# First block of a two-block transformer kernel: reordered ScalarE work in the attention maps' loop, reordered early expert products, subtractions on GpSimd in halves

## The diff under test

POOL's subtraction of a slot becomes two instructions of half the width, with one signal after the second. The scores of the first unit wait for one DVE copy fewer, and the first unit's scores move from bank 4 to 5 (and so on for the others). The early down products that run whole go through `channels_slot`: all hi-weight products first, after `hi_made`, and the `w_lo` products after `split`. Spread g+1 is issued after the down chunk of group g, where it was g+2. The first early up product does its eight products with `act_hi` ahead of its wait for `weighed`. On ACT one evacuation goes ahead of a copy, and in the maps' loop the rounding of a slot goes ahead of the next unit's exponential; the gelu of the bridge row and its weighing on DVE are done inside the early up loop. The diff, cut to its core:

```diff
-SCORES_AT = (4, 5, 0, 4, 5, 4, 2, 5)
+SCORES_AT = (5, 4, 0, 5, 4, 5, 2, 4)
...
             def narrow_lo(name, slots, width):
...
-                    nc.gpsimd.tensor_tensor(used(w_lo[:, k, :], width), used(ring[:, k, :], width),
-                                            used(w_hi[:, k, :].bitcast(F32), width), ALU.subtract).then_inc(s["split"], 1)
+                    for c in (0, 512):
+                        at = slice(c, c + width)
+                        low = nc.gpsimd.tensor_tensor(w_lo[:, k, at], ring[:, k, at], w_hi[:, k, at].bitcast(F32), ALU.subtract)
+                    low.then_inc(s["split"], 1)
             def lo_part(n, k):
...
-                nc.gpsimd.tensor_tensor(w_lo[:, k, :], ring[:, k, :], w_hi[:, k, :].bitcast(F32), ALU.subtract)\
-                    .then_inc(s["split"], 1)
+                for c in (0, 512):
+                    at = slice(c, c + 512)
+                    low = nc.gpsimd.tensor_tensor(w_lo[:, k, at], ring[:, k, at], w_hi[:, k, at].bitcast(F32), ALU.subtract)
+                low.then_inc(s["split"], 1)
...
             in_unit(24)
             pe.wait_ge(s["turned_out_act"], TURN["qk"][1] + 2)
-            pe.wait_ge(s["turned_out_dve"], TURN["qk"][2] + 2)
+            pe.wait_ge(s["turned_out_dve"], TURN["qk"][2] + 1)
             diff_scores(0, 0)
             diff_scores(0, 1)
+            pe.wait_ge(s["turned_out_dve"], TURN["qk"][2] + 2)
             diff_scores(1, 0)
...
             def early_down(k, c0, c1):
                 n = STEP["early_down"] + k
                 if c0 == 0:
-                    wait_slot(pe, n)
                     if k >= 3:
                         pe.wait_ge(s["gelu_done"], k - 2)
                     if k - 3 >= E_FIRST:
                         pe.wait_ge(s["early_weighed"], k - 2 - E_FIRST)
+                    if c1 == KD:
+                        channels_slot(n, bank[:, 4 + k % 3, 0:T], h_t)
+                        return
+                    wait_slot(pe, n)
...
             spread(0)
-            spread(1)
             for g in range(GROUPS):
                 for i in range(CHUNKS):
                     at = g * CHUNKS + i
                     early_down(E_FIRST + at // KD, at % KD, at % KD + 1)
-                if g + 2 < GROUPS:
-                    spread(g + 2)
+                if g + 1 < GROUPS:
+                    spread(g + 1)
...
+            def up_first(n, u):
+                wait_slot(pe, n)
+                pe.wait_ge(s["act_hi_made"], 1)
+                x, w = (lambda t: both(act_t, every, u, slice(t * P, (t + 1) * P))), lambda h: both(w_parts, every, n % NS, slice(h * 512, (h + 1) * 512))
+                for t in range(TT):
+                    for h in range(2):
+                        pe.matmul(bank[:, 2 * t + h, :], x(t)[0], w(h)[0], start=True, stop=False, skip_group_check=True)
+                        pe.matmul(bank[:, 2 * t + h, :], x(t)[0], w(h)[1], start=False, stop=False, skip_group_check=True)
+                pe.wait_ge(s["weighed"], 1)
+                for t in range(TT):
+                    for h in range(2):
+                        mm = pe.matmul(bank[:, 2 * t + h, :], x(t)[1], w(h)[0], start=False, stop=False, skip_group_check=True)
+                mm.then_inc(s["spent"], 1)
...
-                up(n, n % NS, k % U3, k + 1, start=(k == 0))
+                if k == 0:
+                    up_first(n, 0)
+                else:
+                    up(n, n % NS, k % U3, k + 1)
...
             hi_parts(12 + NS)
+            diff_evac(2, 6)
             in_copied(2)
-            diff_evac(2, 6)
...
             diff_exp(0)
             for u in range(8):
+                hi_parts(13 + u + NS)
                 if u + 1 < 8:
                     diff_exp(u + 1)
-                hi_parts(13 + u + NS)
                 act.wait_ge(s["diff_turned"], u + 1)
...
+                if k == 13:
+                    gelu(STEP["bridge"] + 1, 0, 7)
...
             hi_parts(X + 4)
-            gelu(X + 1, 0, 7)
             hi_parts(X + 5)
...
             for k in range(EARLY):
                 lo_part(STEP["early_up"] + k + NS)
                 if k + 3 < EARLY:
                     act_lo(k + 3)
                 if k == 8:
                     trig_arg()
+                if k == EARLY - 2:
+                    weigh(0, 0, STEP["late"] - 2)
...
-            for k in range(3):
-                weigh(k, k, STEP["late"])
+            for k in range(1, 3):
+                weigh(k, k, STEP["late"] - 2 + k)
```

More of the change, by code:

```diff
@@ L1670, in act_hi, with gelu @@
                 nc.scalar.copy(act_t[0][:, k % 3, :], gates[:, k, :]).then_inc(s["act_hi_made"], 1)
+            def gelu(spent, u, at=None):
+                act.wait_ge(s["spent"], spent)
+                nc.scalar.activation(bank[:, 4 + u, T:2 * T], bank[:, 4 + u if at is None else at, 0:T], ACT.Gelu).then_inc(s["gelu_done"], 1)
             act.wait_ge(s["spread_weighed"], GROUPS)
@@ L1682, in _ @@
                     nc.scalar.activation(rope[:, 66:130], rope[:, 66:130], ACT.Sin).then_inc(s["trig_done"], 1)
+                if k == 13:
+                    gelu(STEP["bridge"] + 1, 0, 7)
             X = STEP["late"] - 1
             U3 = 3
-            def gelu(spent, u, at=None):
-                act.wait_ge(s["spent"], spent)
-                nc.scalar.activation(bank[:, 4 + u, T:2 * T], bank[:, 4 + u if at is None else at, 0:T], ACT.Gelu).then_inc(s["gelu_done"], 1)
             hi_parts(X + 4)
-            gelu(X + 1, 0, 7)
             hi_parts(X + 5)
@@ L2501, in _ @@
             for k in range(3):
-                weigh(k, k, STEP["late"])
+                act_lo(k)
+            dve.wait_ge(s["split"], DVE_FIRST)
+            for k in range(EARLY):
+                lo_part(STEP["early_up"] + k + NS)
+                if k + 3 < EARLY:
+                    act_lo(k + 3)
+                if k == 8:
+                    trig_arg()
+                if k == EARLY - 2:
+                    weigh(0, 0, STEP["late"] - 2)
+            for k in range(1, 3):
+                weigh(k, k, STEP["late"] - 2 + k)
             with dve.Fori(1, LATE // U3) as r:
```

## The computation

```python
def one_block(qb):                       # differential attention, 4 heads, 2 query blocks: 8 units
    s = einsum('bqhmd,bkhmd->bhmqk', qb, k) * scale
    p = softmax(s, axis=-1)
    a = p[:, :, 0] - lam * p[:, :, 1]
    return einsum('bhqk,bkhe->bqhe', a, v)
...
q = (xb @ w_query).reshape(tb, 8, 2, 128)          # expert layer: 128 x 128 experts
s = einsum('thpd,hpnd->thpn', q, sub_keys)
top_s, top_i = lax.top_k(s, 16)                    # 16 best of each half, then 16 best pairs
...
gate = softmax(best_s, axis=-1)
act = gelu(einsum('thkd,td->thk', expert_down[eid], xb))
out = einsum('thkd,thk->td', expert_up[eid], gate * act)
```

## Where the time went without the edit

| what | value |
|---|---|
| time, median of 3 runs | 1527.74 us (1527.37 to 1529.24) |
| the profiled execution | 1527.57 us, span 1525.8 us |
| PE busy | 1482.2 us, 97% of the span |
| ACT busy | 760.4 us, 50% |
| DVE busy | 845.5 us, 55% |
| POOL busy | 958.3 us, 63% |
| POOL, subtraction of line 460 | 392 times, mean 2402 ns |
| ACT, rounding of line 1373 | 452 times, mean 1050 ns |

### One profiled run, no edit

How to read it: one execution, slowest core, us unless ns; L and a number is a source line. 1 busy time by engine, 2 the same in 40 slices (tenths; PEclk the granted TensorE clock), 3 DMA queues, 4 the chain that set the end, 5 groups by cost and what they waited for, 6 DMA issues and landing times.

```text
span 1525.8 us, 26618 instructions
## 1 busy us (share of the span) xinstructions
PE 1482.2 (97%) x9614; PEld 1342.2 (88%) x9614; DVE 845.5 (55%) x2084; ACT 760.4 (50%) x1270; POOL 958.3 (63%) x409
## 2 busy tenths in 40 slices
PE   7999999999999999999999999999899999999997
PEld 6689999999999888889999999987799789899996
DVE  4554389979997655532222222244477834366565
ACT  6566554454444544444444444456566455544443
POOL 6558888865554000068888888877744365588885
PEclk9999999999999999999999999999999999999999
DMA  7436566543334566655666665656532344465563
GB/s 246 140 106 191 171 191 235 180 153 113 117 118 139 188 195 194 194 171 189 186 186 189 183 191 183 188 192 195 163 113 91 131 127 137 125 181 189 181 187 115
DMA packets 69490, 254.18 MB, mean 167 GB/s; under 512 B 7776, under 2 KB 8032, under 8 KB 68768
## 3 DMA queue, kind: packets, MB, share of 16 engines
q1 hardware_dynamic: 67248, 244.35, 51.5%
q10 hardware_dynamic: 1728, 6.68, 1.2%
q0 software_dynamic: 432, 2.07, 0.4%
HBM read 249.91 MB, written 3.15 MB: 166 GB/s over the span
## 4 chain that ended last, share of the span: by engine, by line
PE 60%; issue 20%; POOL 16%; DVE 2%; ACT 1%; DMA 1%; POOLq 0%; ACTq 0%; DVEq 0%
PE bank L495 19%; PE bank L496 19%; PE bank L497 19%; POOL w_lo L460 15%; PE bank L886 4%; DMA ring<-weights_in 1%; POOL w_lo L454 0%; POOLq L470 0%; ACT w_hi L1373 0%; ACT h_hi L1442 0%; DVE xres L2083 0%; POOLq L459 0%; DVE work L2437 0%; DVE w_lo L2468 0%; DVE act_lo L2473 0%
## 5 line engine op out<-in xcount | busy, mean ns | idle before, releaser
L460 POOL TENSOR_TENSOR w_lo<-ring,w_hi 128x1024 fp32r<-128x1024 f32 x392 | 940.4, 2402 | 542.3 <-ACT w_hi L1373 535.5
L1373 ACT CAST w_hi<-ring 128x1024 fp32r<-128x1024 f32 x452 | 474.1, 1050 | 614.5 <-PE bank L497 481.4
L495 PE MATMUL bank<-h_hi,w_hi 128*128 128x256 f32 x1376 | 394.6, 287 | 2.8 <-POOL w_lo L460 2.3
L497 PE MATMUL bank<-h_hi,w_lo 128*128 128x256 f32 x1376 | 389.2, 283 | 0.0
L496 PE MATMUL bank<-h_lo,w_hi 128*128 128x256 f32 x1376 | 389.1, 283 | 0.0
L495 PEld LDWEIGHTS bank<-h_hi,w_hi 128*128 128x128 f32 x1376 | 263.3, 191 | 6.7 <-POOL w_lo L460 2.7
L496 PEld LDWEIGHTS bank<-h_lo,w_hi 128*128 128x128 f32 x1376 | 263.5, 192 | 3.3
L497 PEld LDWEIGHTS bank<-h_hi,w_lo 128*128 128x128 f32 x1376 | 263.2, 191 | 0.0
L495 PE MATMUL bank<-w_hi,act_hi 128*128 128x512 f32 x600 | 234.9, 392 | 4.4 <-DVE act_lo L2473 1.5
L496 PE MATMUL bank<-w_lo,act_hi 128*128 128x512 f32 x600 | 234.5, 391 | 0.0
L497 PE MATMUL bank<-w_hi,act_lo 128*128 128x512 f32 x600 | 233.4, 389 | 0.0
(11 more groups left out here) (428 smaller groups left out, 2124.1 us busy)
## 6 DMA issues: line engine op xcount, KB each, us to landing
ring<-weights_in SPq DMA_DIRECT2D x463, 512.0 KB, 3.5
mem_kv<-arena ACTq DMA_DIRECT2D x2, 1024.0 KB, 6.9
arena<-mem_kv ACTq DMA_DIRECT2D x2, 1024.0 KB, 6.9
xres<-x_in SPq DMA_DIRECT2D x2, 512.0 KB, 6.6
arena<-mem_in POOLq DMA_DIRECT2D x1, 1024.0 KB, 8.2
arena<-rows_in ACTq DMA_DIRECT2D x2, 512.0 KB, 5.2
arena<-consts_in POOLq DMA_DIRECT2D x1, 512.0 KB, 9.3
arena<-consts_in ACTq DMA_DIRECT2D x2, 256.0 KB, 5.8
```

The source lines that it names most:

```text
L460: nc.gpsimd.tensor_tensor(w_lo[:, k, :], ring[:, k, :], w_hi[:, k, :].bitcast(F32), ALU.subtract)\
L495: pe.matmul(out_, a[0], b[0], start=start, stop=False, **kw)
L497: return pe.matmul(out_, a[1], b[0], start=False, stop=stop, **kw)
L1373: nc.scalar.copy(w_hi[:, k, :], ring[:, k, :]).then_inc(s["hi_made"], 1)
```

## On the chip

New time over old: 0.9941, so faster.

The changed kernel took 1519.29 us (median of 4 runs, 1518.86 to 1520.04) against 1528.49 us in the same comparison: ratio 0.9941, 95% interval 0.9929 to 0.9954, so 9.2 us faster by the medians. The profiled execution took 1518.92 us with a span of 1517.1 us, 8.7 us less than before.

A forecast was written before the change was run, and what follows sets the result against it. TensorE was taken to set the pace through single gaps; closed gaps stated as 8.8 us, less 1 to 2 us for POOL and 1 us for DVE's chain, gave net 6.2 us off, 1521.5 us, range 1517.5 to 1526.5.

The forecast's parts named there:

- scores wait for an evacuation, ahead of the maps' loop: Ahead of the attention maps, TensorE's scores wait 0.7 us for an evacuation that now goes first: 0.6 us off.
- maps' loop, rounding ahead of the exponential: Products of line 706 wait for ACT's copy queued behind a rounding; 1.2 plus about 0.25 for six others: 2.7 us off.
- early down products wait for w_lo: These products no longer wait for w_lo at their start: at most the 1.4 us wait on POOL, say 1.0 off.
- spreads wait for one-hots: The spreads wait twice, 1.2 us, for the one-hots; a down chunk between spread 0 and 1 takes off about 0.6 us.
- first up product waits for act_lo: The first up product needs only act_hi at first, so its act_lo wait ends: 1.2 of 1.5 us off.
- last loop waits for its first gelu and weighing: Early gelu and weighing end TensorE's wait on line 2499: 1.5 us off.
- POOL's halves: 392 slots cost POOL 0.15 us each, 59 us, nearly all hidden; 1 to 2 us shows in the kernel time.
- DVE's chain behind the maps: DVE's chain behind the attention maps' loop may eat part of that loop's gain: 1 us lost.
- The bound: Where the change acts, TensorE sets the pace; its waits in the first 820 us are single gaps, not a steady stall.
- The sum: All closed gaps in TensorE's waits together, before costs: stated as 8.8 us off.
- the sign: A DVE act_lo took 2.6 us where 0.42 is usual; DVE may wait less behind POOL, with no gain sized.
- The deductions: Costs set against the closed gaps: 1 to 2 us for POOL's shorter instructions and 1 us for DVE's chain.

## Review

### Why the prediction had the direction and the range right and the halves wrong

The forecast was 1521.5 us, 6.2 us faster, in a range of 1517.5 to 1526.5 us. The kernel took 1519.29 us, 9.2 us faster. The main cause of the outcome is that PE, which bounds the first block, lost single gaps worth 9.0 us in six places, and that the largest gain, 2.7 us in the attention maps' loop, rests on POOL's subtraction being cut in halves: with it in one piece, and nothing else different, the loop lost 1.5 us, because that subtraction blocked a 0.17 us DVE operation for up to 1.80 us.

The terms, each as predicted and as the starts of shared instructions in the two traces give it:

| gap | predicted, us | measured, us |
|---|---|---|
| scores wait for an evacuation, ahead of the maps' loop | 0.6 | 0.7; about 0.4 over all traces |
| maps' loop, rounding ahead of the exponential | 2.7 | 2.7, with the halves |
| early down products wait for w_lo | 1.0 | 1.6 |
| spreads wait for one-hots | 0.6 | 0.8 |
| first up product waits for act_lo | 1.2 | 1.4 |
| last loop waits for its first gelu and weighing | 1.5 | 1.7 |
| POOL's halves | -1 to -2 | -0.3 at one wait, and see below |
| DVE's chain behind the maps gives some back | -1 | 0 |

- **The bound.** That PE sets the pace and that its listed single waits are the gain was right: the changed kernel was 8.84 us ahead when the last loop began, and nothing of it was given back in the 340 us of that loop.
- **The sum.** The forecast said 8.8 us before deductions, but its six terms add to 0.6 + 2.7 + 1.0 + 0.6 + 1.2 + 1.5 = 7.6 us: a slip of addition. That the six terms came out at 9.0 us is a coincidence and no merit of it. From 7.6 us the same deductions (2.6 us, by its own net of 6.2) give 5.0 us, about 1522.7 us. The terms measured more because early down gave 0.6 us more than its term and the others up to 0.2 more, and the deductions hardly came.
- **The maps' loop.** The size was right: 2.7 us forecast for the loop, 2.74 us measured. The mechanism was incomplete, so the size was in part luck. The step was to let ACT round the next weight slot ahead of the next exponential. With only the maps' part of the change in the kernel before, the time rose to 1529.2 us from 1527.9 us. An earlier rounding releases POOL's subtraction earlier, and in this place it then overlaps DVE's tiny shift operation, on which ACT's exponential waits. The shift lasted up to 1.80 us instead of 0.17 and ended with the subtraction. The prediction looked only at ACT, which waits when the rounding would run, and did not ask what the rounding would trigger.
- **The halves.** This is the step that failed: the subtraction in two instructions was booked as a cost of 1 to 2 us. Put back in one piece, with all else changed, the kernel took 1522.9 us, 5.0 us ahead of the kernel before in the same comparison instead of 9.2; by the traces the maps' loop lost 1.5 us where it gained 2.7 with halves. The kernel before with the halves and nothing else was 1.5 us faster. The price per slot was well judged: POOL worked 62 us more, 59 us were forecast. But with the halves alone PE saw 0.3 us of this, at its wait for w_lo ahead of the early down products. The prediction even quoted the sign, a DVE subtraction (act_lo, ahead of the up products) of 2.6 us where 0.42 is usual, and set no time for it.
- **That it is this block.** With whole subtractions but the shift done by ACT the kernel took 1519.1 us, as fast as with halves, and the loop gained 3.1 us. So the halves are one way to free the shift, and not the only one. With halves but the rounding back in its old place it took 1522.6 us and the loop's period was 4.65 us again, against 4.27.
- **Early down.** Called at most 1.4 us, it gave 1.6: with this part alone ACT's roundings moved by 1.64 us, and PE's wait for POOL left the list. The weight loads' wait in that place, 1.6 us in the kernel before, was the better measure than the 1.4 us of the products.
- **First up product.** Two edits aim at one gap. Halves alone recovered 1.05 us of it, by shortening the block of act_lo; the whole change without halves, in which this product waits for act_lo last, recovered 1.37 us; both together also 1.37. Such gains must not be added.
- **Untested alone.** The spreads, the reordered up product and the early gelu and weighing had no run of their own. Their gains are read from where they arise in the traces (0.82, 1.37 and 1.69 us).
- **The deductions.** DVE's chain behind the maps, booked at 1 us, gave nothing back: the changed kernel was 3.34 us ahead at the loop's end and 3.32 us ahead at the roundings just before the early down products.

The Trainium skill has the rule behind the block: SBUF — State Buffer, section "Who interferes with whom", says that VectorE and GpSimd share one port pair as a lock held for the whole instruction, that `tensor_scalar` can enter a mode that takes it, and that a two-input operation from SBUF contends with a GpSimd instruction that reads SBUF. The traces agree: the 128x2 shift, SBUF to SBUF, ended 0.02 us after the 2.40 us subtraction that it met, and an act_lo, with two SBUF inputs, took 2.6 us where 0.42 is usual.

What stays open is the second block. From its start to its end the lead moved by 0.1 to 0.7 us either way: from 8.84 to 8.66 us with the change, from 1.22 to 1.94 with halves alone, from 4.47 to 3.77 with all but the halves. No experiment told these apart. So nearly half of the 1.5 us that the halves alone gave is unexplained.

### What to carry to other kernels

When an operation is moved earlier, follow what it releases: here ACT's rounding released a POOL subtraction onto a 0.17 us DVE operation on the critical chain, and an order that is worth 2.7 us in its loop cost 1.5 us there until the subtraction was cut. Where POOL and DVE work side by side, look for DVE operations whose maximum is several times their median; here their excess was the rest of a POOL instruction, and it could be shortened by smaller POOL pieces or removed by giving the small operation to ACT. A part of a change that looks like pure cost may be what makes another part work, so price the pair and not only the pieces.

### What the runs showed of the hardware

- A DVE operation that meets POOL's subtraction shows no idle time: its own duration grows (0.17 to 1.80 us for 128x2 elements). The shift ended 0.02 us after the POOL instruction, and the act_lo of 2.6 us ended 0.27 us after it (484.70 against 484.43 us). With two POOL instructions back to back it got in between them: with halves the longest shift was 1.15 us and the longest act_lo 1.5 us, against 1.80 and 2.6.
- Not every DVE operation is held: a `tensor_scalar` that reads PSUM (128x256) took 0.48 us in every unit of the changed kernel's loop, also at 71.07 us, 0.14 us after a POOL subtraction had begun.
- The cut costs little: two 512-wide halves back to back took 2.55 us against 2.40 us for the whole, so 0.15 us per slot; POOL's busy time grew by 62 us over 392 slots, 0.16 us each.
